# Eight of the 30 convolution taps on TensorE moved to GpSimd, with VectorE taking up their sum after the query and key norms

### Which function is being tuned?

```python
def conformer_conv(u, dw, dw_bias, gn_gain, gn_bias):
    val, gate = jnp.split(u, 2, axis=-1)
    g = val * jax.nn.sigmoid(gate)
    y = lax.conv_general_dilated(g, dw[:, None, :], window_strides=(1,), padding=[(CONV_KERNEL - 1, 0)],
                                 dimension_numbers=('NWC', 'WIO', 'NWC'), feature_group_count=CONV_WIDTH) + dw_bias
    ...                                     # group norm over channels, gain, bias
    return jax.nn.silu(yn)

# even layer
a = diff_attention(q, k, v, ...)
c = conformer_conv(u, ...)
x = x + jnp.concatenate([a, c], axis=-1) @ ab_w_out[j]
```

### What was edited?

TensorE computes taps 20 to 30 of chunks 2 and 3 (22 products for 30). GpSimd computes taps 16 to 19 of both, in 14 instructions of 128x256 elements: a first tap with the bias, then a product and an addition for each further tap. It does so after it has built 17 diagonals, and builds the last 5 afterwards. Its tile takes the part of `diag_b` that falls free. VectorE still computes taps 0 to 15, and its first tap of chunks 2 and 3 now adds GpSimd's sum in place of the bias; this part of its queue (taps 0 and 1) moves from ahead of the query and key norms to behind them. TensorE's products now stand 11 + 6, 2 and 3 in its queue.

```diff
-PE_TAPS = 15
+PE_TAPS = 11
+POOL_TAPS = 4
+DVE_TAPS = TAPS - PE_TAPS - POOL_TAPS
...
+            make_diags(0, 17)
+            pool.wait_ge(c_g, 2)
+            for k in range(POOL_TAPS):
+                for c in range(2):
+                    tap, ch = DVE_TAPS + k, 2 + c
+                    w, v = dw[:, tap * 4 + ch:tap * 4 + ch + 1], conv_in[:, ch, tap:tap + T]
+                    if k == 0:
+                        pool.tensor_scalar(pool_sum[:, c, :], v, w, par[:, C_DWB + ch:C_DWB + ch + 1], ALU.mult, ALU.add).then_inc(c_pool, 1)
+                    else:
+                        if k > 1:
+                            pool.wait_ge(c_pool, 4 * k - 2 + 2 * c - 3)
+                        pool.tensor_scalar(pool_tap[:, c, :], v, w, None, ALU.mult).then_inc(c_pool, 1)
+                        pool.wait_ge(c_pool, 2 + 4 * (k - 1) + 2 * c + 1)
+                        pool.tensor_tensor(pool_sum[:, c, :], pool_sum[:, c, :], pool_tap[:, c, :], ALU.add).then_inc(c_pool, 1)
+            make_diags(17, 2 * PE_TAPS)
...
                     for c in (2 * i, 2 * i + 1):
-                        dve.tensor_scalar(conv_y[:, c, :], conv_in[:, c, 0:T], dw[:, c:c + 1], par[:, C_DWB + c:C_DWB + c + 1],
-                                          ALU.mult, ALU.add).then_inc(c_y, 1)
+                        if i == 0:
+                            dve.tensor_scalar(...)          # as before
+                        else:
+                            dve.wait_ge(c_pool, 4 * POOL_TAPS - 2)
+                            dve.scalar_tensor_tensor(out=conv_y[:, c, :], in0=conv_in[:, c, 0:T], scalar=dw[:, c:c + 1],
+                                                     in1=pool_sum[:, c - 2, :], op0=ALU.mult, op1=ALU.add).then_inc(c_y, 1)
...
             conv_taps(0, 28, TAPS)
-            conv_taps(1, 0, 2)
             for i in range(4):
                 qk_norm(i)
+            conv_taps(1, 0, 2)
...
-            conv_part(1, 0, 9)
+            conv_part(1, 0, 6)
...             # the transposes of the attention weights
-            conv_part(1, 9, 11)
+            conv_part(1, 6, 8)
...             # the attention's output and its mean square
-            conv_part(1, 11, PE_TAPS).then_inc(c_pe, 1)
+            conv_part(1, 8, PE_TAPS).then_inc(c_pe, 1)
```

More of the change, by code:

```diff
@@ L131, in build @@
          p_0, p_1, w_t, conv_in, lam, smx, nmx, ssum, rsum, par_rows, dw_rows, lam_rows, lam_prod, mix_rows) = phase([
-            ("diag_b", [P, 2 * PE_TAPS - 16, P], F32), ("ident_b", [P, P], BF16), ("mask_b", [P, P], BF16),
+            ("diag_b", [P, 14, P], F32), ("ident_b", [P, P], BF16), ("mask_b", [P, P], BF16),
             ("conv_y", [P, 4, T], F32),
@@ L168, in diag @@
             return diag_a[:, n, :] if n < 16 else diag_b[:, n - 16, :]
+        pool_sum, pool_tap = (diag_b[:, 6 + 4 * i:10 + 4 * i, :].rearrange("p a t -> p (a t)").rearrange("p (c t) -> p c t", c=2)
+                              for i in range(2))
         def qk_inv_of(i):
@@ L203, in build @@
         lam_d, lam_e, sub_g, lb_d = sem("lam_d"), sem("lam_e"), sem("sub_g"), sem("lb_d")
-        c_s, c_g, c_y, c_diag, c_pe, c_sum = (sem(k) for k in "c_s c_g c_y c_diag c_pe c_sum".split())
+        c_s, c_g, c_y, c_diag, c_pe, c_sum, c_pool = (sem(k) for k in "c_s c_g c_y c_diag c_pe c_sum c_pool".split())
         qk_raw, qk_sq, qk_ms, qk_ln, qk_rs, q_n, v_cp = (sem(k) for k in "qk_raw qk_sq qk_ms qk_ln qk_rs q_n v_cp".split())
@@ L374, in _, with make_diags @@
             pool.wait_ge(par_cp, 2)
-            for c in range(2):
-                for k in range(PE_TAPS):
+            def make_diags(first, end):
+                for n in range(first, end):
+                    c, k = n // PE_TAPS, n % PE_TAPS
                     col = (TAPS - PE_TAPS + k) * 4 + 2 + c
-                    pool.tensor_scalar(diag(c * PE_TAPS + k), ident[:], dw[:, col:col + 1], None, ALU.mult).then_inc(c_diag, 1)
+                    pool.tensor_scalar(diag(n), ident[:], dw[:, col:col + 1], None, ALU.mult).then_inc(c_diag, 1)
+            make_diags(0, 17)
[13 more added lines that the diff above has]
+            make_diags(17, 2 * PE_TAPS)
             pool.wait_ge(o_part, 1)
@@ L658, in conv_taps @@
                     for c in (2 * i, 2 * i + 1):
-                        dve.tensor_scalar(conv_y[:, c, :], conv_in[:, c, 0:T], dw[:, c:c + 1], par[:, C_DWB + c:C_DWB + c + 1],
-                                          ALU.mult, ALU.add).then_inc(c_y, 1)
+                        if i == 0:
+                            dve.tensor_scalar(conv_y[:, c, :], conv_in[:, c, 0:T], dw[:, c:c + 1], par[:, C_DWB + c:C_DWB + c + 1],
+                                              ALU.mult, ALU.add).then_inc(c_y, 1)
+                        else:
+                            dve.wait_ge(c_pool, 4 * POOL_TAPS - 2)
+                            dve.scalar_tensor_tensor(out=conv_y[:, c, :], in0=conv_in[:, c, 0:T], scalar=dw[:, c:c + 1],
+                                                     in1=pool_sum[:, c - 2, :], op0=ALU.mult, op1=ALU.add).then_inc(c_y, 1)
                     first = 1
@@ L731, in _ @@
             weights(1, p_1)
-            conv_taps(1, 8, TAPS - PE_TAPS)
+            conv_taps(1, 8, DVE_TAPS)
             dve.wait_ge(c_pe, 1)
-            dve.wait_ge(c_y, 4 * TAPS - 2 * PE_TAPS)
+            dve.wait_ge(c_y, 2 * TAPS + 2 * DVE_TAPS)
             dve.tensor_tensor(conv_y[:, 2:4, :], bank[:, 0, :].rearrange("p (a t) -> p a t", a=2), conv_y[:, 2:4, :],
```

### What did one profiled run look like?

The page is one execution under the profiler, slowest core; times in us unless marked ns, Lnnn a source line. Parts: engine busy times, 40 slices in busy tenths (PEclk is TensorE's granted clock), DMA queues, the critical chain, the costliest instruction groups (busy, mean ns, idle before and its releaser), DMA issues.

```text
span 1456.6 us, 18601 instructions
## 1 busy us (share of the span) xinstructions
PE 1443.0 (99%) x7257; PEld 1211.6 (83%) x7257; DVE 1221.3 (84%) x1081; ACT 992.3 (68%) x874; POOL 149.8 (10%) x216
## 2 busy tenths in 40 slices
PE   9999999999999999999999999999999999999998
PEld 8978888888898788888888888888888888888886
DVE  7977666677686798998988988988898898898997
ACT  6567434365546678777777777777777777777774
POOL 8305300000262011000000000000000000000200
PEclk9999999999999999999999999999999999999999
DMA  9504955546501399999999999999999999999994
GB/s 350 178 18 156 316 189 197 180 150 207 191 30 52 121 360 408 408 401 393 363 388 392 368 377 402 363 379 398 371 364 396 387 371 386 394 366 374 408 402 165
DMA packets 206450, 441.34 MB, mean 303 GB/s; under 512 B 7153, under 2 KB 52394, under 8 KB 206298
## 3 DMA queue, kind: packets, MB, share of 16 engines
q1 hardware_dynamic: 202848, 424.78, 79.3%
q0 software_dynamic: 3472, 15.38, 2.7%
q10 hardware_dynamic: 42, 0.01, 0.0%
HBM read 433.32 MB, written 10.49 MB: 305 GB/s over the span
## 4 chain that ended last, share of the span: by engine, by line
PE 95%; DVE 2%; ACT 1%; issue 1%; DMA 0%; DVEq 0%; ACTq 0%
PE bank L1577 25%; PE bank L1579 25%; PE bank L1578 25%; PE bank L1645 8%; PE bank L1648 4%; PE bank L1894 2%; PE bank L2054 2%; PE bank L1776 1%; PE bank L1633 1%; PE bank L1876 1%; PE bank L1875 1%; DVE w_l L310 0%; PE bank L1765 0%; PE bank L1978 0%; ACT xn L1178 0%
## 5 line engine op out<-in xcount | busy, mean ns | idle before, releaser
L310 DVE TENSOR_TENSOR w_l<-raw,w_h 128x2048 fp32r<-128x2048 f32 x402 | 920.0, 2291 | 141.5 <-ACT w_h L305 140.7
L305 ACT ACTIVATE w_h<-raw 128x2048 fp32r<-128x2048 f32 x402 | 771.5, 1919 | 360.7 <-PE bank L1579 266.1
L1577 PE MATMUL bank<-w_h,hs_h 128*128 128x512 f32 x892 | 354.2, 397 | 1.0 <-DVE hs_l L1046 0.6
L1579 PE MATMUL bank<-w_h,hs_l 128*128 128x512 f32 x892 | 348.5, 391 | 0.0
L1578 PE MATMUL bank<-w_l,hs_h 128*128 128x512 f32 x892 | 347.8, 390 | 0.0
L1579 PEld LDWEIGHTS bank<-w_h,hs_l 128*128 128x128 f32 x892 | 167.5, 188 | 35.9
L1577 PEld LDWEIGHTS bank<-w_h,hs_h 128*128 128x128 f32 x892 | 167.7, 188 | 35.3 <-issue 1.8
L1578 PEld LDWEIGHTS bank<-w_l,hs_h 128*128 128x128 f32 x892 | 167.9, 188 | 33.0
L1577 PE MATMUL bank<-w_h,ma_h 128*128 128x512 f32 x448 | 174.8, 390 | 0.0
L1579 PE MATMUL bank<-w_h,ma_l 128*128 128x512 f32 x448 | 174.5, 390 | 0.0
L1578 PE MATMUL bank<-w_l,ma_h 128*128 128x512 f32 x448 | 174.5, 390 | 0.0
(11 more groups left out here) (320 smaller groups left out, 1570.0 us busy)
## 6 DMA issues: line engine op xcount, KB each, us to landing
raw<-in_moe_w_in SPq DMA_DIRECT2D x224, 1024.0 KB, 7.1
raw<-in_moe_w_out SPq DMA_DIRECT2D x112, 1024.0 KB, 6.7
raw<-in_ffn_w_in SPq DMA_DIRECT2D x22, 1024.0 KB, 5.0
raw<-in_hgrn_w_in SPq DMA_DIRECT2D x16, 1024.0 KB, 5.3
raw<-in_ffn_w_out SPq DMA_DIRECT2D x11, 1024.0 KB, 4.9
raw<-in_ab_w_in SPq DMA_DIRECT2D x9, 1024.0 KB, 11.0
raw<-in_ab_w_out SPq DMA_DIRECT2D x4, 1024.0 KB, 4.9
raw<-in_hgrn_w_out SPq DMA_DIRECT2D x4, 1024.0 KB, 4.8
```

The source lines that it names most:

```text
L305: act.activation(w_h[:, u0 % S, :], raw[:, u0 % R, :], ACT.Copy).then_inc(w_high, 1)
L310: eng.tensor_tensor(w_l[:, u0 % S, :], raw[:, u0 % R, :], w_h[:, u0 % S, :], ALU.subtract).then_inc(w_low, 1)
L1577: pe.matmul(o, a_high, b_high, start=start, stop=False, skip_group_check=True)
L1579: return pe.matmul(o, a_low, b_high, start=False, stop=stop, skip_group_check=True)
```

### What were the times without the change?

| | |
|---|---|
| median of three runs | 1458.93 us (1457.87 to 1458.99) |
| the profiled execution's own time | 1458.37 us |
| its span | 1456.6 us |
| TensorE busy | 1443.0 us (99%) |
| VectorE busy | 1221.3 us (84%) |
| ScalarE busy | 992.3 us (68%) |
| GpSimd busy | 149.8 us (10%) |
| TensorE's share of the chain that ended last | 95% |
| mean granted TensorE clock | 0.998 |
| stretch of the attention and the convolution's shared chunks | 67 to 102 us |

### What was expected?

TensorE, busy 99% of the span, was taken as the bound; only where its queue can run on earlier counts. Seven taps save nothing, the eighth 0.4 us: 1458.9 - 0.4 = 1458.5 us, range 1457.4 to 1460.6 us.

### What happened to the run time?

New time over old: 1.0019, so close to no change.

The changed kernel takes 1461.64 us (median of 20 runs, 1459.13 to 1465.03) where the kernel before, run beside it, takes 1458.68 us (20 runs, 1457.79 to 1462.14). The ratio is 1.0019, with a 95% interval of 1.0013 to 1.0025: it is slower by 1.9 to 3.6 us, and outside the range that was forecast.

The account below looks back on a forecast made before the run.

Parts of the forecast that it names:

- Eight taps are 3.6 us of TensorE's work: Seven taps ahead of the attention-weight transposes, which wait for VectorE's weights until 91.55 us: about 3 us idle, nothing saved.
- The eighth tap: In TensorE's last group, three taps for four end 0.45 us earlier, so VectorE's sum, which waited 1.01 us, starts 0.45 us earlier.
- GpSimd is in time: GpSimd's 14 instructions, started near 37.6 us, end near 56 to 66.5 us, before VectorE wants the sum at about 71.5 us.
- The key norm ends at about 71.5 us: In VectorE's queue the key norm is done at about 71.5 us; VectorE wants GpSimd's sum behind it and has idle time afterwards.
- VectorE's chain of maxima and exponentials is left alone: The chain ahead of the attention weights, written from 89.88 to 91.55 us, was claimed to be untouched by the change.
- A slower clock after the new idle time ahead of the transposes: TensorE's clock dropping after the new idle 3 us would cost about 3 us; slower by over 0.2% overall had chance 0.16.
- Additions on GpSimd of 3 us each: Beside VectorE's subtractions, they would bring GpSimd's sum near 76 us, row maxima some 3 us late: 1461.5 us; no separate chance.

### Why was the prediction wrong?

The forecast was 1458.5 us, no measurable change; measured were 1461.64 us against 1458.68 us, 0.19% slower (0.13 to 0.25%). The main cause: GpSimd's convolution instructions hold up VectorE's own taps by some 4.4 us between 36 and 61 us. VectorE's key norm then ends at 75.62 us for 73.07, TensorE idles 2.45 us for it, and its clock falls to 1.2 GHz. The same 14 instructions added to the kernel before, with nothing taken from TensorE, cost 6.0 us (1465.05 us for 1459.03). A second cause, seen by itself, is the idle time that the removed taps themselves leave on TensorE: with GpSimd's instructions left out the kernel still took 1460.77 us, and with TensorE kept at work in that gap 1458.27 us, against 1459.03 and 1459.58 us of the kernel before (ratios 1.0009 and 0.9993; neither interval excludes 1, and the two traces carry the finding: VectorE's addition of TensorE's part comes 1.3 us later than before in the one and 0.4 us sooner in the other, counted from the start of VectorE's first group of taps beside GpSimd's). In the changed kernel's own trace that gap is 2.33 us and its clock does not fall behind it, so a share of this second cause in the change's own loss is not shown.

Point by point (where a time is said to be counted from the first group, that is VectorE's first group of taps beside GpSimd's, 36.60 us before and 36.81 us after):

- *Eight taps are 3.6 us of TensorE's work, of which seven stand in front of a wait and save nothing.* Right that they save nothing: TensorE waited 2.33 us ahead of the transposes, and 3.30 us where GpSimd's taps were left out. In that last case they cost time as well, by the clock. (The forecast has 17 taps end near 87.6 us; its own terms give 87.5.)
- *The eighth tap lets VectorE add TensorE's part 0.45 us earlier.* Right in size where nothing else was in the way: 0.42 us, counted from the first group, with GpSimd's taps left out and TensorE kept at work.
- *GpSimd is in time.* Right, and beside the point. Its sum was ready at 54.84 us, earlier than the 56 to 66.5 us estimated, and VectorE took it up at 75.5 us.
- *The key norm ends at about 71.5 us, since taps 0 and 1 move behind it.* This is the step that failed. It asked what VectorE does to GpSimd, and not what GpSimd does to VectorE. The norm ended at 75.62 us: two groups of eight VectorE taps went from 3.46 to 5.3 us. With GpSimd's instructions left out it ended at 72.1 us, 1.4 us sooner than before when counted from the first group (37.07 us there), as the move of the two taps promised. The trace of the kernel before held a hint of it: beside GpSimd's diagonals such a group took 3.46 us, without them 3.25 us. What would have shown more was not in it, namely a GpSimd instruction of 128x256 elements beside VectorE's taps.
- *VectorE's chain of maxima and exponentials is left alone.* This fell with the step before, and with the slow scores: the attention weights came at 93.72 us for 89.88.
- *A slower clock after the new idle time ahead of the transposes would cost about 3 us; no row of before shows one.* It was named as a way to lose, and the 1458.5 us put it at nothing. In the whole change it did not happen there: the clock stayed at 2.4 GHz behind 2.33 us of idle time. It fell after 2.45 us of idle time ahead of the scores, which the forecast did not have, to 1.2 GHz for some 3.3 us. With GpSimd's instructions left out it did happen where it was named, behind 3.30 us, and cost 1.7 us by the two traces (1.3 us later against 0.4 us sooner), not 3. In the whole change the clock's share is 1.6 us of the 3.2 us that VectorE's addition of TensorE's part comes late, counted from the first group: with TensorE kept at work ahead of the scores, or in both gaps, the key norm ended as late and that addition came 1.6 us late. The times give 1.8 us (2.8 us lost, and 1.0 us with TensorE kept at work in both gaps); the intervals of these two ratios (1.0013 to 1.0025 and 0.9998 to 1.0016) overlap a little, so the split is an estimate. The forecast's "no row of before" holds for the rows it shows, not for the whole trace: at 493 us the kernel before falls to 1.2 GHz, at an idle stretch of 0.79 us.
- *Additions on GpSimd of 3 us each would bring its sum too late.* They took 0.74 us, and 2.55 us where one met VectorE's subtraction. Two of six did, and the sum was never late.

The new order of VectorE's queue was the good part of the change: with the old order put back the kernel took 1464.31 us, a ratio of 1.0039 for the change's 1.0019, some 2.9 us more.

The page "SBUF — State Buffer" of the Trainium skill, section "Who interferes with whom", states the rule that was missed: a VectorE instruction with two SBUF inputs contends with a GpSimd instruction that reads SBUF. The traces agree as far as the addition goes, where a tap of 0.47 us took 0.96 us and ended behind it; beside a product it took 0.69 us and ended 0.17 us ahead of that product (44.47 and 44.64 us), so that "fully blocks", as that page of the Trainium skill, section "Summary: rules for kernel authors", has it for the second of such a pair, is more than was seen there. That it takes two operands is not shown: VectorE's taps with one operand met only GpSimd's diagonals of 128x128, beside which they took 0.41 us after the change and 0.56 and 0.45 us before, for 0.41 us alone. The page "GPSIMD Engine Reference" of the Trainium skill, section "Engine selection", calls GpSimd nearly as fast as the line rate with one input and about twice as slow as VectorE with two. The measurements stand against the first half: its product of 128x256 took 1.09 us beside a busy VectorE (0.92 us is the median of eight one-input instructions of that shape elsewhere in the kernel before), and VectorE's one-input tap of the same shape 0.41 to 0.43 us. The second half is nearer: 0.74 us for GpSimd's addition, 0.47 us for VectorE's two-input tap.

### What carries over to other kernels?

Before elementwise work goes to an idle GpSimd, ask what VectorE runs at the same time: if those are instructions with two operands in SBUF, price their slowdown (here 0.2 to 0.5 us on instructions of 0.47 us, 4.4 us in all for 14 instructions of GpSimd), and follow it to the next engine that waits for VectorE. Work taken from the bounding engine ahead of a wait saves nothing, and the gap that it leaves can cost more than nothing, because the engine's clock may fall behind it; fill such a gap or leave the work there. An experiment that adds the suspected instructions to the old kernel, their result unused, prices the contention directly.

### What did the runs show of the hardware?

- A VectorE tap of 128x256 f32 with two inputs in SBUF takes 0.47 us alone, 0.69 us when it starts beside a GpSimd product with one input and 0.96 us beside a GpSimd addition with two. In the other direction a GpSimd addition of 0.74 us took 2.55 us when VectorE's subtraction of 2.28 us was already running. A product of 1.09 us took 3.21 us in the kernel before with GpSimd's taps added, though it started 0.21 us ahead of such a subtraction.
- GpSimd's product with one input (1.09 us) is slower than its addition of two (0.74 us), for the same shape, both beside VectorE's taps.
- TensorE's granted clock fell to 1.2 GHz behind idle stretches of 2.45 and 3.30 us, and stayed at 2.4 GHz behind one of 2.33 us in three profiles. The length of one gap does not decide it alone: at 493 us the kernel before fell at one of 0.79 us, and the changed kernel, with the same gap, did not.
- The changed kernel's 20 runs lie 5.9 us apart; their time followed its mean granted clock, from 1460.2 us at 0.999 and above to 1463.9 us at 0.996 and below. With TensorE kept at work in both gaps no such order was seen.
